# A hybrid decoder step on eight cores: attention scores as pairs of 64-row matmuls on keys and queries kept as laid out

## The chip, the cores and the metric

One Trainium2 chip, all eight of its cores, one program on each. The cores do not talk to each other: each works on its own 256 of the 2048 prompt positions, and on its own one of the eight decode samples. The metric is the device time of one execution in microseconds, taken on the slowest core; smaller is better. The inner names below are those of the five engines: PE (TensorE), DVE (VectorE), ACT (ScalarE), POOL (GpSimd) and SP (SyncE, which here issues most of the DMAs).

## The reference, cut to what matters

One layer of a decoder. The part that the change touches is the differential attention of four heads: every head has two halves c of queries and keys, 64 wide each, two softmaxes, and their difference weighs the values.

```
def _diff_attend(q, k, v, q_pos, k_pos, lam):
    s = jnp.einsum('bqhcd,bkhcd->bhcqk', q, k, preferred_element_type=jnp.float32) * (D_HEAD_QK ** -0.5)
    dist = (q_pos[:, None] - k_pos[None, :]).astype(jnp.float32)
    bias = -_alibi_slopes()[:, None, None] * dist
    s = jnp.where(dist >= 0, s + bias[:, None], -jnp.inf)
    p = jax.nn.softmax(s, axis=-1)
    p = p[:, :, 0] - lam * p[:, :, 1]
    return jnp.einsum('bhqk,bkhd->bqhd', p.astype(v.dtype), v)
```

Around it stand the input projection (with a short convolution and a linear recurrence), the output projection, and a SwiGLU feed-forward layer. All of it is float32.

## The kernel before, in words

The program has three blocks, with a barrier of all engines between them.

**Projection** (`projection`). Eight groups of 256 positions are projected, tile after tile, in the order of the list TILES. A float32 product is made of three matmuls on values that were split into a rounded part (hi) and the rest (lo): hi·hi, lo·hi and hi·lo. In the last group, after the tiles of the recurrence ("x", "g"), come four query tiles ("q"), two value tiles ("v") and one tile for the sample ("s"). PE writes each into one of three PSUM banks, ACT copies them out (L519 to L536), and keys and values are stored to DRAM (kz, vz).

**Attention** (`attention`). Eight steps s: head h = s // 2, and 128 of the core's 256 queries. In a step the scores of 128 queries against 2048 keys are made for both halves c, in two stretches ck of 1024 keys: four units of 128x1024 scores. The scores lie in two PSUM buffers SB of two banks each.

- PE makes a unit by `score` (L1054), four 128-row matmuls of 512 columns. To have 128 rows out of 64-wide halves, the keys stand twice: the rounded part in partitions 0 to 63 and the rest in partitions 64 to 127 (`k_st`, in the tensor sb_w_hi), and the query stands twice as well. One matmul with the rounded query then gives q_hi·k_hi + q_hi·k_lo, the other with q_lo the rest. Unit r uses SB[r % 2], so unit r is written while unit r-1 is read.
- DVE reads a unit by `reduce` (L1227), which adds the position bias and takes the running minimum. ACT makes the exponentials of a half (`exps`, L1156), DVE divides and subtracts (`combine`: reciprocal L1235, ratio L1236, two halves of the weighted difference L1240, a diagonal L1244), PE transposes the result (`turn`, L1065), ACT copies it out of PSUM (`copies`, L1165) and PE weighs the values of the head before (`weigh`, L1077).
- The doubled layout has to be made. `load_k` (L125) loads each half of a head's keys twice from DRAM, four DMAs of 512 KB a head into one buffer `kraw`, which is sb_raw; the next head's load waits until the split of the one before is done. ACT rounds a half (`round_k`, L146, 128x2048), and `low_k` (L153) subtracts in partitions 64 to 127: on DVE for head 0, on POOL for heads 1 to 3. `load_q` (L115) copies a head's queries on chip into both partition halves, `round_q` (L132) and `low_q` (L138) split them, one head at a time: head 0 in the projection, the others within the attention.
- POOL has besides the sample's own attention: it gathers its pages, multiplies (L1017) and adds up (L1025).

**Channel mixing** (`channel_mixing`): output projection and feed-forward layer. The change leaves it alone.

The order within each engine is written out by hand. In a step DVE does the four reads of step s+1, a split of queries now and then, and then `combine(s)`. PE does the second two units of step s+1, half the weighing of the head before, the first two units of step s+2, and `turn(s)`.

The projection's last ACT work stands in the same queue as the splits: after the first "v" tile ACT does `round_k` of head 1, and only then copies out the second "v" tile and the "s" tile. PE's last matmuls of the block (L461) and the barrier wait for these.

Of the kernel before, what the change touches and what calls it, by code (L numbers as in the profile page):

```python
# [128 lines left out]
def round_q(act, mods, h, to):  # L129

    act.wait_ge(mods["q_in"], 16 * 4 * (h + 1))
    act.activation(to[:], mods["qraw"], ACT.Copy, scale=SCALE / SLOPE[h]).then_inc(mods["q_rounded"], 1)  # L132


def low_q(dve, mods, h, hi, lo):

    dve.wait_ge(mods["q_rounded"], h + 1)
    dve.scalar_tensor_tensor(out=lo[:], in0=mods["qraw"], scalar=SCALE / SLOPE[h], in1=hi[:].bitcast(F32),  # L138
                             op0=ALU.mult, op1=ALU.subtract).then_inc(mods["q_split"], 1)


def round_k(act, mods, h, *halves):

    for c in halves:
        act.wait_ge(mods["k_in"][c], 16 * 2 * (h + 1))
        act.activation(mods["k_st"][h % 2][:, c, :], mods["kraw"][:, c, :], ACT.Copy).then_inc(mods["k_rounded"], 1)  # L146


def low_k(e, mods, h, *halves):
    for c in halves:  # L150
        e.wait_ge(mods["k_rounded"], 2 * h + c + 1)
        k_st, kraw = mods["k_st"][h % 2], mods["kraw"]
        e.tensor_tensor(k_st[DH:P, c, :], kraw[DH:P, c, :], k_st[DH:P, c, :].bitcast(F32), ALU.subtract  # L153
                        ).then_inc(mods["k_split"], 1)


def projection(nc, mods, io):

    with ExitStack() as ctx:  # L159
# [58 lines left out]
        q_raw_in, d_in, k_rounded, k_split = (mods[n] for n in ("q_in", "d_in", "k_rounded", "k_split"))  # L218
# [19 lines left out]
        def _(sy):  # L238
# [226 lines left out]
        def _(act):  # L465
# [1439 lines left out]
```

## Time and profile before

| what | us |
|---|---|
| median of 3 runs (from 822.49 to 826.16) | 824.66 |
| the profiled execution, its own time | 821.88 |
| span of its slowest core (core 3), which the profile shows | 820.1 |
| spans of the eight cores | 804.2 to 820.1 |
| core 3: DVE's first instruction in the attention block | 448.6 |
| core 3: DVE's last instruction in the attention block | 564.1 |

| engine | busy us of 820.1 |
|---|---|
| PE | 702.0 |
| DVE | 528.0 |
| ACT | 404.8 |
| POOL | 344.6 |

A time in the trace is counted from the start of the span. Of core 3's 820 us the attention takes 115.5, so its steps are read one by one in the timelines, engine by engine. A timeline row has the start, the duration, the engine, the line of the kernel, the operation, what it writes and reads, and in brackets how long the engine stood idle before it and who ended that.

### The profile page before, as it was taken

To read this page: it belongs to the slowest core of one execution; us is meant where nothing else is said; L and a number is where in the kernel's file an instruction comes from. 1 tells how busy PE (TensorE), PEld (TensorE's weight loads), DVE (VectorE), ACT (ScalarE), POOL (GpSimd) and SP (SyncE) were. 2 spreads that over 40 slices of the span, in tenths; PEclk is the share of its full clock that TensorE was granted. 3 is DMA by queue.
4 is the path that set the end of the run, shared out by engine and by line. 5 is a ranking of instruction groups with operands and counts; after the bars stand their busy time and mean duration, and the time that the engine had idled before them with its cause. 6 is when DMAs were issued, how large, how long until landed. Compare 5 with 4: busy or idle time off the path is not lost. (4 is left out here: it accounts for less than half of the span.)

```text
span 820.1 us, 12471 instructions; the slowest of 8 cores (804.2 to 820.1 us)
## 1 busy us (share of the span) xinstructions
PE 702.0 (86%) x5003; PEld 640.6 (78%) x5003; DVE 528.0 (64%) x734; ACT 404.8 (49%) x666; POOL 344.6 (42%) x172
## 2 busy tenths in 40 slices
PE   1668698779999999998993777799879999999994
PEld 0358588678989898888981556688869999999994
DVE  0424758697889797979470799972464887762003
ACT  0243582626564646463742664655554554555421
POOL 1235023051423323104001575423445999988842
PEclk9988899889999999999997897999979999999997
DMA  8857620415151506045669966064971666555401
GB/s 204 245 187 202 204 78 20 141 45 172 42 166 40 187 26 194 14 142 131 178 56 119 232 173 161 6 206 143 292 285 33 203 205 205 175 167 173 129 1 52
DMA packets 55869, 115.47 MB, mean 141 GB/s; under 512 B 9217, under 2 KB 32513, under 8 KB 54402
## 3 DMA queue, kind: packets, MB, share of 16 engines
q1 hardware_dynamic: 45042, 102.85, 44.1%
q10 hardware_dynamic: 10128, 9.72, 4.2%
q0 software_dynamic: 640, 2.10, 0.9%
q8 instruction: 40, 0.66, 0.3%
q14 instruction: 19, 0.16, 0.1%
HBM read 103.08 MB, written 10.52 MB: 139 GB/s over the span
## 5 line engine op out<-in xcount | busy, mean ns | idle before, releaser
L1463 PE MATMUL c_tile<-sb_h_hi,sb_w_hi 128*128 128x260 f32 (+1 forms) x416 | 121.7, 293 | 8.1 <-DVE sb_h_lo L1698 6.0
L329 POOL TENSOR_TENSOR a_sq<-sb_x 128x1024 f32<-128x1024 f32 (+1 forms) x16 | 36.5, 2284 | 200.2 <-DMA sb_x<-xT 172.3
L1463 PE MATMUL c_tile<-sb_h_lo,sb_w_hi 128*128 128x260 f32 (+1 forms) x416 | 119.8, 288 | 0.0
L1395 POOL TENSOR_TENSOR sb_w_o_lo<-sb_raw,sb_w_hi 128x1024 fp32r<-128x1024 f32 (+1 forms) x34 | 81.2, 2407 | 32.8 <-ACT sb_w_hi L1561 32.8
L418 PE MATMUL a_proj<-a_h_hi,sb_w_hi 128*128 128x256 f32 (+1 forms) x320 | 92.3, 288 | 0.0
L418 PE MATMUL a_proj<-a_h_hi,a_w_lo 128*128 128x256 f32 (+1 forms) x320 | 90.9, 284 | 0.0
L418 PE MATMUL a_proj<-a_h_lo,sb_w_hi 128*128 128x256 f32 (+1 forms) x320 | 90.8, 284 | 0.0
L1463 PEld LDWEIGHTS c_tile<-sb_h_hi,sb_w_hi 128*128 128x128 f32 x416 | 80.7, 194 | 9.9 <-issue 6.4
L1395 POOL TENSOR_TENSOR c_w_lo<-c_raw,sb_w_hi 128x1024 fp32r<-128x1024 f32 (+1 forms) x33 | 80.2, 2452 | 14.5 <-ACT sb_w_hi L1561 14.5
L418 PE MATMUL a_proj<-sb_h_hi,sb_w_hi 128*128 128x256 f32 x256 | 76.1, 297 | 11.1 <-DVE sb_h_lo L795 5.8
L1463 PEld LDWEIGHTS c_tile<-sb_h_lo,sb_w_hi 128*128 128x128 f32 x416 | 80.7, 194 | 0.2
L418 PE MATMUL a_proj<-sb_h_lo,sb_w_hi 128*128 128x256 f32 x256 | 74.8, 292 | 0.0
L418 PE MATMUL a_proj<-sb_h_hi,a_w_lo 128*128 128x256 f32 x256 | 74.5, 291 | 0.0
L1736 DVE SCALAR_TENSOR_TENSOR c_ft<-c_zu,c_zb,c_sg 128x256 f32<-128x256 f32 (+1 forms) x44 | 67.3, 1568 | 3.1 <-ACT c_sg L1620 2.5
L1463 PE MATMUL c_tile<-sb_h_hi,sb_w_o_lo 128*128 128x260 f32 (+1 forms) x224 | 64.8, 289 | 0.0
L153 POOL TENSOR_TENSOR sb_w_hi<-sb_raw,sb_w_hi 64x2048 fp32r<-64x2048 f32 x6 | 27.6, 4619 | 81.6 <-POOLq L159 65.4
L418 PEld LDWEIGHTS a_proj<-a_h_lo,sb_w_hi 128*128 128x128 f32 x320 | 61.3, 192 | 0.4
L418 PEld LDWEIGHTS a_proj<-a_h_hi,sb_w_hi 128*128 128x128 f32 x320 | 61.0, 191 | 0.6 <-ACT a_gr L528 0.2
L418 PEld LDWEIGHTS a_proj<-a_h_hi,a_w_lo 128*128 128x128 f32 x320 | 61.2, 191 | 0.0
L418 PEld LDWEIGHTS a_proj<-sb_h_hi,sb_w_hi 128*128 128x128 f32 x256 | 51.6, 202 | 12.2 <-DVE sb_h_lo L795 6.0
L1463 PE MATMUL c_tile<-sb_h_hi,c_w_lo 128*128 128x260 f32 (+1 forms) x192 | 54.7, 285 | 0.0
L1656 DVE RECIPROCAL c_rstd<-c_rstd 128x258 f32<-128x258 f32 x4 | 7.1, 1765 | 72.8 <-ACT c_rstd L1568 72.8
(283 smaller groups left out, 2042.1 us busy)
## 6 DMA issues: line engine op xcount, KB each, us to landing
sb_raw<-w_ada SPq DMA_DIRECT2D x40, 512.0 KB, 6.6
sb_raw<-w_in SPq DMA_DIRECT2D x20, 512.0 KB, 6.2
sb_x<-xT SPq DMA_DIRECT2D x9, 1024.0 KB, 8.7
sb_raw<-kz SPq DMA_DIRECT2D x16, 512.0 KB, 9.0
sb_raw<-w_gate SPq DMA_DIRECT2D x12, 512.0 KB, 4.4
sb_raw<-w_up SPq DMA_DIRECT2D x12, 512.0 KB, 4.5
c_raw<-w_gate SPq DMA_DIRECT2D x10, 512.0 KB, 4.8
c_raw<-w_up SPq DMA_DIRECT2D x10, 512.0 KB, 4.6
```

Source lines behind the costliest of these rows:

```text
L153: e.tensor_tensor(k_st[DH:P, c, :], kraw[DH:P, c, :], k_st[DH:P, c, :].bitcast(F32), ALU.subtract).then_inc(mods["k_split"], 1)
L329: link(pool.tensor_tensor(sq[:, :, 0:W], xh, xh, ALU.mult))
L418: mm = pe.matmul(o, a, b, start=k == t == 0, stop=k == KT - 1 and t == 2)
L1395: return e.tensor_tensor(w_lo(n)[:, 0:size(n)], raw(n), w_hi(n)[:, 0:size(n)].bitcast(F32), ALU.subtract)
L1463: mm = pe.matmul(to[:, 0:W], a[:, f], b[:, k, 0:W], start=first and k == ks[0] and t == 0, stop=last and k == ks[-1] and t == 2)
L1656: dve.reciprocal(rstd[:], rstd[:]).then_inc(inverted, 1)
L1736: dve.scalar_tensor_tensor(out=ft[:, f % 2, a:b], in0=zu[:, f % 2, a:b], scalar=zb[:, 1, f % 2, t:t + 1], in1=sg[:, f % 2, a:b], op0=ALU.a ...
```

## The change

Keys and queries stay as the projection lays them out: the two halves c of a head in partitions 0 to 63 and 64 to 127. `load_k` becomes one DMA of 1 MB a head, into one of two buffers (h % 2), and waits only for the split of two heads before. `round_k` and `low_k` become one instruction each a head, over all 128 partitions; `low_k` of head 1 moves from POOL in the attention to DVE in the projection. `load_q` is gone: ACT rounds each query tile right behind its evacuation, and DVE subtracts, for all four heads within the projection.

`score(s, ck)` now makes both halves c of a stretch at once: for each 512 keys the three products q_hi·k_hi, q_hi·k_lo and q_lo·k_hi, each as a pair of 64-row matmuls, rows 0 to 63 into SB[0] and rows 64 to 127 into SB[1]. It waits until both reads of the pair before are done. DVE reads in the order of the stretches, and the first half of `combine(s)` moves in between the second and the third read of step s+1; the other half (`combine_rest`) stays behind the fourth.

```diff
-def load_k(e, mods, io, h, *halves):
-    for c in halves:
-        if h:
-            e.wait_ge(mods["k_split"], 2 * (h - 1) + c + 1)
-        for part in range(2):
-            e.dma_start(mods["kraw"][DH * part:DH * (part + 1), c, :], io["kz"][h, DH * c:DH * (c + 1), :]
-                        ).then_inc(mods["k_in"][c], 16)
+def load_k(e, mods, io, h):
+    if h >= 2:
+        e.wait_ge(mods["k_split"], h - 1)
+    e.dma_start(mods["kraw"][:, h % 2, :], io["kz"][h]).then_inc(mods["k_in"][h % 2], 16)
...
-            load_k(sy, mods, io, 0, 0, 1)
-            sy.wait_ge(evacuated, TILE_AT[LASTG, "q", 0] + 1)
-            load_q(sy, mods, 0)
+            load_k(sy, mods, io, 0)
+            load_k(sy, mods, io, 1)
...
-            load_k(sy, mods, io, 1, 0, 1)
...
+                    if kind == "q":
+                        act.wait_ge(evacuated, n + 1)
+                        act.activation(mods["q_hi"][:, i, :], q_sb[:, i, 0:OWN], ACT.Copy, scale=SCALE / SLOPE[i]
+                                       ).then_inc(mods["q_rounded"], 1)
...
-            def score(s, u):
+            def score(s, ck):
...
-                if r >= 2:
-                    pe.wait_ge(reduced, r - 1)
+                if p:
+                    pe.wait_ge(reduced, 2 * p)
                 for t in range(WIDE // CUT):
                     k0 = WIDE * ck + CUT * t
-                    for i, q in enumerate((q_hi, q_lo)):
-                        mm = pe.matmul(SB[r % 2][:, CUT * t:CUT * (t + 1)], q[h % 2][:, c, qt * P:(qt + 1) * P],
-                                       k_st[h % 2][:, c, k0:k0 + CUT], start=i == 0, stop=i == 1)
+                    for i, (q, k) in enumerate(((q_hi, k_hi), (q_hi, k_lo), (q_lo, k_hi))):
+                        for c in range(2):
+                            rows = slice(DH * c, DH * (c + 1))
+                            mm = pe.matmul(SB[c][:, CUT * t:CUT * (t + 1)], q[rows, h, qt * P:(qt + 1) * P],
+                                           k[h % 2][rows, k0:k0 + CUT], start=i == 0, stop=i == 2)
...
-                    act.wait_ge(reduced, 4 * s + 2 * c + 2)
+                    act.wait_ge(reduced, 4 * s + c + 3)
...
-                        if u == 1 and s and not odd and h + 1 < NH:
-                            low_q(dve, mods, h + 1, q_hi[(h + 1) % 2], q_lo[(h + 1) % 2])
-                if s == 0:
-                    low_q(dve, mods, 1, q_hi[1], q_lo[1])
-                combine(s)
+                        if u == 1:
+                            combine(s)
...
+                combine_rest(s)
```

**ACT at the end of the projection.** sb_q<-a_proj copies a query tile out, sb_h_hi<-sb_q and sb_h_hi<-sb_kout round queries, sb_w_hi<-sb_raw rounds keys, a_vout and a_rows are the last two tiles. Before:

```order
L530 ACTIVATE sb_q<-a_proj 128x258 x2
L663 DMA q_row<-sb_q 128x4x1
L665 DMA k_row<-sb_k_new 128x4x1
L668 ACT_TABLE_LOAD
L668 ACTIVATE sb_y_mix<-sb_y_mix 128x1032
L132 ACTIVATE sb_h_hi<-sb_kout 128x512
L671 ACTIVATE sb_h_hi<-sb_y_mix 128x4x258
L534 ACTIVATE a_vout<-a_proj 128x512
L545 DMA vz<-a_vout 128x512
L146 ACTIVATE sb_w_hi<-sb_raw 128x2048 x2
L534 ACTIVATE a_vout<-a_proj 128x512
```

And now:

```order
L502 ACTIVATE sb_q<-a_proj 128x258
L627 ACTIVATE sb_h_hi<-sb_q 128x256
L639 DMA q_row<-sb_q 128x4x1
L641 DMA k_row<-sb_k_new 128x4x1
L644 ACT_TABLE_LOAD
L644 ACTIVATE sb_y_mix<-sb_y_mix 128x1032
L646 ACTIVATE sb_h_hi<-sb_y_mix 128x4x258
L506 ACTIVATE a_vout<-a_proj 128x512
L517 DMA vz<-a_vout 128x512
L121 ACTIVATE sb_w_hi<-sb_raw 128x2048
L506 ACTIVATE a_vout<-a_proj 128x512
```

The rounding of queries stands right behind each query tile, and between the two value tiles one rounding of head 1's keys is left of two; its load is now issued right behind head 0's.

**DVE in a step of the attention.** The ISA rows with 128x1024 are the reads, L1240 (now L1211 and L1195) the halves of the weighted difference. The reads of step 2 and `combine(1)`, before:

```order
L1227 ISA sb_s_last,b_mx<-b_score,sb_x 128x1024
L1227 ISA b_mx 128x1
L1227 ISA sb_s_last,b_mx<-b_score,sb_x,b_mx 128x1024
L1227 ISA b_mx 128x1
L1227 ISA sb_s_last,b_mx<-b_score,sb_x 128x1024
L1227 ISA b_mx 128x1
L1227 ISA sb_s_last,b_mx<-b_score,sb_x,b_mx 128x1024
L1227 ISA b_mx 128x1
L1235 RECIPROCAL b_rec<-b_sums 128x2
L1236 SCALAR_TENSOR_TENSOR b_ratio<-b_sums,b_rec,sb_neglam 128x1
L1240 SCALAR_TENSOR_TENSOR b_s<-b_s,b_ratio 128x1024 x2
L1244 TENSOR_SCALAR b_diag<-sb_ident,b_rec 128x128
```

And now:

```order
L1188 ISA sb_s_last,b_mx<-b_score,sb_x 128x1024
L1188 ISA b_mx 128x1
L1206 RECIPROCAL b_rec<-b_sums 128x2
L1207 SCALAR_TENSOR_TENSOR b_ratio<-b_sums,b_rec,sb_neglam 128x1
L1211 SCALAR_TENSOR_TENSOR b_s<-b_s,b_ratio 128x1024
L1188 ISA sb_s_last,b_mx<-b_score,sb_x,b_mx 128x1024
L1188 ISA b_mx 128x1
L1188 ISA sb_s_last,b_mx<-b_score,sb_x,b_mx 128x1024
L1188 ISA b_mx 128x1
L1195 SCALAR_TENSOR_TENSOR b_s<-b_s,b_ratio 128x1024
L1199 TENSOR_SCALAR b_diag<-sb_ident,b_rec 128x128
```

The first row is the second read of the step. Reciprocal, ratio and the first half of the difference now lie between the second and the third read, while PE writes the next pair of units.

**PE in a step of the attention.** b_score is a score matmul, b_turn a transpose, b_o the weighing. One stretch between two weighings, now:

```order
L1026 MATMUL b_score<-sb_w_hi,sb_h_hi 128x512 x4
L1026 MATMUL b_score<-sb_w_hi,sb_h_lo 128x512 x2
L1026 MATMUL b_score<-sb_w_hi,sb_h_hi 128x512 x4
L1026 MATMUL b_score<-sb_w_hi,sb_h_lo 128x512 x2
L1049 MATMUL b_o<-b_p_t,b_v 128x256 x8
L1026 MATMUL b_score<-sb_w_hi,sb_h_hi 128x512 x4
L1026 MATMUL b_score<-sb_w_hi,sb_h_lo 128x512 x2
L1026 MATMUL b_score<-sb_w_hi,sb_h_hi 128x512 x4
L1026 MATMUL b_score<-sb_w_hi,sb_h_lo 128x512 x2
L1037 MATMUL b_turn<-sb_ident,sb_s_last 128x128 x16
```

A step has 24 score matmuls of 64 rows, in two groups of twelve, where it had 16 of 128 rows in four groups of four; the places of weighing and transposes are the same.

## Rows read from the trace of the kernel before

**Rows 1.** PE timeline, core 3: last matmul of the last tile, then the turn.
```profile
434.56 0.40 PE L418 MATMUL a_proj<-a_w_v,a_h_lo 128*2 128x512 f32 x1
447.36 0.58 PE L461 MATMUL a_norm<-sb_ident,a_rows 2*128 2x2 f32 x4 [12.40 <-ACT a_rows L536]
```
**Rows 2.** ACT timeline, core 3: head 1's key roundings and the second value tile.
```profile
438.56 1.91 ACT L146 ACTIVATE sb_w_hi<-sb_raw 128x2048 fp32r<-128x2048 f32 x1 [11.26 <-DMA sb_raw<-kz]
443.91 1.91 ACT L146 ACTIVATE sb_w_hi<-sb_raw 128x2048 fp32r<-128x2048 f32 x1 [3.44 <-DMA sb_raw<-kz]
445.73 0.58 ACT L534 ACTIVATE a_vout<-a_proj 128x512 f32<-128x512 f32 x1
```
**Rows 3.** Timeline of SP's DMA issues, core 3: head 0's key loads.
```profile
397.52 2.66 SPq L125 DMA_DIRECT2D sb_raw<-kz  x4
```
**Rows 4.** ACT timeline, core 3: head 0's two key roundings.
```profile
412.85 3.71 ACT L146 ACTIVATE sb_w_hi<-sb_raw 128x2048 fp32r<-128x2048 f32 x2
```
**Rows 5.** PE timeline, core 3: score matmuls close together, and further apart later.
```profile
454.30 0.39 PE L1054 MATMUL b_score<-sb_w_hi,sb_h_lo 128*128 128x512 f32 x1
...
454.76 0.40 PE L1054 MATMUL b_score<-sb_w_hi,sb_h_lo 128*128 128x512 f32 x1
...
463.22 0.63 PE L1054 MATMUL b_score<-sb_w_hi,sb_h_hi 128*128 128x512 f32 x1
463.65 0.63 PE L1054 MATMUL b_score<-sb_w_hi,sb_h_lo 128*128 128x512 f32 x1
```
**Rows 6.** DVE timeline, core 3: reads of scores, two half differences, the last instruction.
```profile
450.94 1.22 DVE L1227 CUSTOM_DVE_ANT_0 b_s<-b_score,sb_x 128x1024 f32<-128x1024 f32 x1 [2.17 <-PE b_score L1054]
...
453.76 1.22 DVE L1227 CUSTOM_DVE_ANT_0 b_s<-b_score,sb_x 128x1024 f32<-128x1024 f32 x1
...
455.20 1.28 DVE L1227 CUSTOM_DVE_ANT_0 b_s<-b_score,sb_x,b_mx 128x1024 f32<-128x1024 f32 x1 [0.21 <-PE b_score L1054]
...
462.75 2.48 DVE L1240 SCALAR_TENSOR_TENSOR b_s<-b_s,b_ratio 128x1024 f32<-128x1024 f32 x2
...
465.35 1.21 DVE L1227 CUSTOM_DVE_ANT_0 sb_s_last<-b_score,sb_x 128x1024 f32<-128x1024 f32 x1
...
498.37 1.21 DVE L1227 CUSTOM_DVE_ANT_0 b_s<-b_score,sb_x 128x1024 f32<-128x1024 f32 x1
...
525.45 1.21 DVE L1227 CUSTOM_DVE_ANT_0 b_s<-b_score,sb_x 128x1024 f32<-128x1024 f32 x1
...
564.12 0.17 DVE L1283 COPY o_mix<-b_o_s 128x8 f32<-128x8 f32 x1
```
**Rows 7.** DVE timeline, core 3: a split of queries and two half differences.
```profile
480.52 6.16 DVE L138 SCALAR_TENSOR_TENSOR sb_h_lo<-sb_kout,sb_h_hi 128x512 fp32r<-128x512 f32 x1
...
518.59 6.74 DVE L1240 SCALAR_TENSOR_TENSOR b_s<-b_s,b_ratio 128x1024 f32<-128x1024 f32 x2
```
**Rows 8.** POOL timeline, core 3: product, a key split, sums, head 3's key splits.
```profile
480.48 5.65 POOL L1017 TENSOR_TENSOR b_kp<-b_kp,b_qb 128x2560 f32<-128x2560 f32 x1 [3.03 <-DMA b_kp<-cache_k,sb_page_rows]
486.21 4.89 POOL L153 TENSOR_TENSOR sb_w_hi<-sb_raw,sb_w_hi 64x2048 fp32r<-64x2048 f32 x1
491.19 8.52 POOL L1025 TENSOR_TENSOR b_kp<-b_kp 128x1280 f32<-128x1280 f32 x6
...
514.00 9.05 POOL L153 TENSOR_TENSOR sb_w_hi<-sb_raw,sb_w_hi 64x2048 fp32r<-64x2048 f32 x2 [6.71 <-ACT sb_w_hi L146]
```
**Rows 9.** PE timeline, core 3: weighing and transposes of one step.
```profile
529.58 3.61 PE L1077 MATMUL b_o<-b_p_t,b_v 128*128 128x256 f32 x16
...
535.40 1.03 PE L1065 MATMUL b_turn<-sb_ident,sb_s_last 128*128 128x128 f32 x8
536.78 1.12 PE L1065 MATMUL b_turn<-sb_ident,sb_s_last 128*128 128x128 f32 x8 [0.34 <-ACT b_p_t L1165]
```
**Rows 10.** PE timeline, core 3: sixteen matmuls on 32-column strips, early in the projection.
```profile
20.30 1.08 PE L99 MATMUL a_spare<-sb_raw,a_c 128*32 128x128 f32 x16 [0.27 <-DMA sb_raw<-w_ada]
```
**Rows 11.** DVE timeline, core 7: the first read that needs the second bias table.
```profile
444.93 1.23 DVE L1227 CUSTOM_DVE_ANT_0 b_s<-b_score,b_dist 128x1024 f32<-128x1024 f32 x1 [7.62 <-DMA b_dist<-dist]
```

More of the change, by code:

```diff
@@ L108, in modulation_turn, with round_k, low_k @@
     return mm
-def load_q(e, mods, h):
-    for c in range(2):
-        for part in range(2):
-            e.dma_start(mods["qraw"][DH * part:DH * (part + 1), c, :], mods["q"][DH * c:DH * (c + 1), h, 0:OWN]
-                        ).then_inc(mods["q_in"], 16)
-def load_k(e, mods, io, h, *halves):
-    for c in halves:
-        if h:
-            e.wait_ge(mods["k_split"], 2 * (h - 1) + c + 1)
-        for part in range(2):
-            e.dma_start(mods["kraw"][DH * part:DH * (part + 1), c, :], io["kz"][h, DH * c:DH * (c + 1), :]
-                        ).then_inc(mods["k_in"][c], 16)
[L129 to L154, printed above, removed]
+def load_k(e, mods, io, h):
+    if h >= 2:
+        e.wait_ge(mods["k_split"], h - 1)
+    e.dma_start(mods["kraw"][:, h % 2, :], io["kz"][h]).then_inc(mods["k_in"][h % 2], 16)
+def round_k(act, mods, h):
+    act.wait_ge(mods["k_in"][h % 2], 16 * (h // 2 + 1))
+    act.activation(mods["k_hi"][h % 2], mods["kraw"][:, h % 2, :], ACT.Copy).then_inc(mods["k_rounded"], 1)
+def low_k(e, mods, h):
+    e.wait_ge(mods["k_rounded"], h + 1)
+    e.tensor_tensor(mods["k_lo"][h % 2], mods["kraw"][:, h % 2, :], mods["k_hi"][h % 2].bitcast(F32), ALU.subtract
+                    ).then_inc(mods["k_split"], 1)
 def projection(nc, mods, io):
@@ L217, in projection @@
         k_out, v_out, row_out, done_out = mods["k_out"], mods["v_out"], mods["row_out"], mods["done_out"]
[L218 removed]
+        d_in, k_rounded, k_split = (mods[n] for n in ("d_in", "k_rounded", "k_split"))
         h0_rounded, h0_split, mod_dve = sem("h0_rounded"), sem("h0_split"), sem("mod_dve")
@@ L892, in _ @@
                                      ).then_inc(y_done, 1)
-            low_q(dve, mods, 0, mods["q_hi"][0], mods["q_lo"][0])
+            for h in range(1, NH):
+                low_q(h)
+            low_k(dve, mods, 1)
             dve.wait_ge(y_rounded, 1)
@@ L1118, in sample @@
                     mm.then_inc(s_o, 1)
-            for u in range(4):
-                score(0, u)
-            for u in range(2):
-                score(1, u)
+            for ck in range(2):
+                score(0, ck)
+            score(1, 0)
             for s in range(STEPS):
                 h, odd = divmod(s, QT)
-                for u in range(2):
-                    if s + 1 < STEPS:
-                        score(s + 1, 2 + u)
+                if s + 1 < STEPS:
+                    score(s + 1, 1)
                 for u in range(2):
@@ L1135, in _ @@
                         sample(h - 1)
-                for u in range(2):
-                    if s + 2 < STEPS:
-                        score(s + 2, u)
+                if s + 2 < STEPS:
+                    score(s + 2, 0)
                 if s == STEPS - 1:
@@ L1237, in combine @@
                                               in1=mods["neglam"][:], op0=ALU.mult, op1=ALU.mult))
-                for i in range(2):
+                for i in range(1):
                     ks = slice(WIDE * i, WIDE * (i + 1))
```

97 lines of the change are left out of this document (45 added, 52 removed).

## The prediction

> **What bounds the kernel now.** The chain of waits of the page ends in the channel mixing, where the change does nothing; so I read core 3, the slowest, at the two places that the diff touches, first PE's timeline where it stands still, then who ended that. Between the last matmul of the projection and the turn of the sample's row PE stands still for 12.40 us, and ACT ends it [rows 1]. ACT itself waits for DRAM: between the two value tiles it rounds head 1's keys, and the two halves come late, after waits of 11.26 and 3.44 us; only then is the second value tile copied out [rows 2]. This load is late because it shares the buffer with head 0, whose splits must be done first. Head 0's own 2 MB, issued at 397.52 [rows 3], were there when ACT got to them at 412.85: no wait stands in that row [rows 4].
>
> In the attention the reader is to see three limits that take turns. In the first two steps it is the pass from a read to the next write of the buffer and back. In the middle it is POOL: DVE's query split at 480.52 ends at 486.68, just after POOL's product does (486.13), and the half differences at 518.59 take 6.74 us where two undisturbed ones take 2.48 [rows 6 to 8]. From step 4 on it is PE: sixteen matmuls of 0.23 us [rows 5] are 3.7, weighing 3.6 and transposes about 2.5 [rows 9], some 10 us a step in which DVE waits. The attention is 115.5 us, from 448.6 to 564.1.
>
> **The change part by part.** The profiled execution took 821.88 us, 2.8 under the median of 824.66; the sum is made against the former, and the forecast of the median is shifted by 2.8.
>
> *End of the projection.* Both heads' keys are now issued where head 0's were, 1 MB each: together the 2 MB that were in time by 412.85. ACT gets to head 1 at about 427 (438.56 less the wait of 11.26), so both waits of rows 2 go, and one of two roundings of 1.91. Then ACT waits for PE: the sample's tile ends at 434.96, its copy takes some 0.6 like the 0.58 of rows 2, and the turn starts at about 435.9 instead of 447.36: **-11.5**. The cover: DVE now splits head 1 in the projection, after 429.2; 2048 elements a partition are two half differences in length, 2.5 us, and the last split of the block 1.2 more, so it ends near 433, still under PE. ACT rounds four query tiles (half a microsecond each, and a wait for its own copy each), less one rounding of 1.9: it stays ahead of PE's tiles. On SP the four query copies and three of four key DMAs a head go; nothing is queued behind them that is needed earlier.
>
> *One pair of units.* A read takes 1.2 us (455.20 less 453.76 holds one and a gap of 0.21). A buffer freed at 453.76 is read again at 455.20: 1.44 us for four matmuls and the way there and back. If the two matmuls of a pair run at the same time, a unit has six slots of 0.23 instead of four matmuls, so 1.9 us. That they do is not in this trace for rows. The nearest row is of strips of columns: sixteen float32 matmuls of 128 columns take 1.08 us [rows 10], where weighing pays 3.61 for sixteen of 256 columns [rows 9], so 1.8 one after another; they overlap. The bounds of a slot are 0.23 (fully side by side) and 0.46 (one after another); I take 0.23.
>
> *Steps 0 and 1*, 450.94 to 465.35 before, 14.4 us [rows 6]. Now PE may write only after both reads of the pair before. Eight reads are 9.6; four passes of 1.9 are no longer hidden behind reads, and the combine's halves lie inside them: 17.2, **+2.8**. The first scores have two slots more, but PE comes from 1 us of idleness and not 12.4: nothing.
>
> *Steps 2 and 3*, 465.35 to 498.37 before, 33.0 us. Step 2 now needs four reads and two passes, 8.6; step 3 is PE's, 9.6 (below). POOL's product, one split (about 4.8 for twice the partitions) and the sums remain, so DVE's work between tensors in SBUF still waits for POOL's instructions. Before, all of it fell into that stretch; now no query split does. The cost is between nothing and 14.8 (then nothing is won here). About two or three groups begin beside instructions of some 5 us and wait half of one: I take 6.5. So 24.7, **-8.3**.
>
> *Steps 4 and 5*, 498.37 to 525.45 before, 27.1 us. PE's step is now 2.8 for scores, 3.6, 2.5, and about 0.7 for passes between engines: 9.6. Head 3's key split is one instruction of about 4.8 instead of 9.05 with a wait of 6.71 before it [rows 8]; ACT rounds it a step earlier. PE may still wait some 1 us for it: 20.2, **-6.9**.
>
> *Steps 6 and 7 and the end*, 38.7 us before. PE gives back 0.9 in a step, but ACT's exponential of the first half starts only behind the third read and not the second, and the last transposes wait for ACT: **+1.5**.
>
> *Clock and mode.* Where PE had stood still, score matmuls followed one another at 0.43 instead of 0.23 [rows 5], the lower of its two levels, 1.2 against 2.4 GHz. With one pair of buffers PE waits in steps 0 to 3. A unit at the low level is 1.2 us longer: nothing to 7 us for the first six units; I take **+2.5**, since POOL's stretch hides some.
>
> The Trainium skill ("TensorEngine Tiling (Array Packing)", Tiling Modes, Key Properties) says against this change that another tiling mode drains the engine. A matmul lasts 0.40 and the next starts 0.23 after it [rows 5], so a drain would cost at most 0.17, 5.4 us over the 32 changes of mode; by that rule the result would be at most 810. No row here shows it.
>
> Sum: -11.5 + 2.8 - 8.3 - 6.9 + 1.5 + 2.5 = **-19.9**. 821.9 - 19.9 = 802.0, on the median **805 us**; with the bounds of POOL and clock between 797 and 811.
>
> **Rivals.**
> - *The two matmuls of a pair run one after another.* Then a unit is 1.4 us longer, at four passes in steps 0 and 1, two in step 2, and eight units of PE's steps 3 to 6: 14 x 1.4 = 19.6, so 824 at full clock. With PE at the low level in the first six units it is 12 x 0.2 = 2.4 more for each, less the 2.5 already counted: 836. About 829 in the middle, slower. It decides at a slot of 0.47 us, where the sum is nothing. For it: no row with 64 rows. Against it: rows 10.
> - *They overlap in part.* Each matmul brings its own load of weights, two in a slot now. At 0.30 a slot, a third of the way, it is 14 x 6 x 0.07 = 5.9 us: 811. Against it: rows 10 again. The Trainium skill ("TensorE: Matmul & The Clock Gate", Part 3) gives 3.07 times for four strips of rows; at the same loss a pair would take 0.30.
> - *PE idles into the low level, or the second bias table is late.* Core 7, which came to the attention early, waited 7.62 us for that table [rows 11]; now all come early, and step 1 starts about as late as there. Against it: half the key bytes are gone. 4 us of the table and 3 of the clock more: 812.
> - *The stop at the end of the projection stays*, because head 1's keys still come late: 805 + 11.5 = 816. Against it: rows 4.
>
> **How the numbers follow.** Forecast 0.68, partial overlap 0.10, clock or table 0.07, the stop stays 0.03, one after another 0.12. The range reaches from 797 past the middle rivals to 818; it leaves out most of the serial case (0.10), a gain beyond 797 and a piece of the middle rivals, some 0.18 together. Faster by over 0.5% (under 820.5; about what a measurement of this kernel can tell from no change) holds all but the serial case, 0.88; of that 0.05 lies within 0.5% and 0.07 above.
>
> **What would show it.** PE's idle time before the turn falls from 12.40 to about 1. Two score matmuls of 64 rows start nearly together, twelve in about 1.6 us; if they start 0.23 apart throughout, the first rival holds. DVE waits about 0.3 us before the third read and some 0.5 us or more before the first one. Steps 0 and 1 are longer than before, 2 and 3 shorter by about 8, 4 and 5 by about 7. An attention over 112 us on the slowest core would make the forecast wrong, even if the time came out.

## The result: 1.5% faster, 12 us where 20 were forecast

The changed kernel takes 814.24 us (median of 10 runs, 807.35 to 860.81), the one before 823.42 (10 runs, 818.83 to 826.16). The ratio is 0.9851, 95% interval 0.9814 to 0.9888: some 12 us less, where the forecast was 19.9. Comparisons leave out executions in which some cores ran at a lower granted clock than the rest (the medians, which differ by 9.2 us, do not); in the profiled execution of the changed kernel these were cores 2 and 3 (0.907 and 0.916, the others 0.938 to 0.949), so its rows are shown from core 6 and its means are over the other six cores.

PE's timeline on core 6 (start, duration, engine, line, operation, count; in brackets the idle time before it and who ended it):

```profile
432.77 0.40 PE L390 MATMUL a_proj<-a_w_v,a_h_lo 128*2 128x512 f32 x1
433.84 0.41 PE L433 MATMUL a_norm<-sb_ident,a_rows 2*128 2x2 f32 x4 [0.68 <-ACT a_rows L508]
...
455.63 1.22 PE L1026 MATMUL b_score<-sb_w_hi,sb_h_hi 64*128 64x512 f32 x4 [2.68 <-DVE b_mx L1188]
...
458.49 1.75 PE L1037 MATMUL b_turn<-sb_ident,b_s 128*128 128x128 f32 x7
...
478.27 3.72 PE L1049 MATMUL b_o<-b_p_t,b_v 128*128 128x256 f32 x16
481.92 0.73 PE L1026 MATMUL b_score<-sb_w_hi,sb_h_hi 64*128 64x512 f32 x4
482.49 0.39 PE L1026 MATMUL b_score<-sb_w_hi,sb_h_lo 64*128 64x512 f32 x2
482.72 0.62 PE L1026 MATMUL b_score<-sb_w_hi,sb_h_hi 64*128 64x512 f32 x4
483.19 0.40 PE L1026 MATMUL b_score<-sb_w_hi,sb_h_lo 64*128 64x512 f32 x2
483.51 1.09 PE L1037 MATMUL b_turn<-sb_ident,sb_s_last 128*128 128x128 f32 x8
...
503.69 0.73 PE L1026 MATMUL b_score<-sb_w_hi,sb_h_hi 64*128 64x512 f32 x4 [2.38 <-issue]
```

Against [rows 1], the stop before the turn is down from 12.40 to 0.68 us (0.68 on core 3 too). Against [rows 5], twelve matmuls of 64 rows take six slots of 0.23 us and 0.21 more: from 481.92 to the transposes at 483.51 is 1.59 us. The same twelve take 2.86 at 455.63, behind an idle time of 2.68. And at 503.69, in step 5, PE stands still for 2.38 us.

DVE on core 6, the first reads of steps 0 to 4 and 6, the third of step 0 and the two operations that took longest, against [rows 6]:

```profile
436.96 1.23 DVE L1188 CUSTOM_DVE_ANT_0 b_s<-b_score,sb_x 128x1024 f32<-128x1024 f32 x1 [1.79 <-PE b_score L1026]
...
441.89 1.28 DVE L1188 CUSTOM_DVE_ANT_0 b_s<-b_score,sb_x,b_mx 128x1024 f32<-128x1024 f32 x1 [2.55 <-PE b_score L1026]
...
447.50 1.22 DVE L1188 CUSTOM_DVE_ANT_0 b_s<-b_score,b_dist 128x1024 f32<-128x1024 f32 x1 [3.11 <-PE b_score L1026]
...
455.40 6.38 DVE L1195 SCALAR_TENSOR_TENSOR b_s<-b_s,b_ratio 128x1024 f32<-128x1024 f32 x1
...
461.90 1.21 DVE L1188 CUSTOM_DVE_ANT_0 sb_s_last<-b_score,sb_x 128x1024 f32<-128x1024 f32 x1
...
474.17 1.21 DVE L1188 CUSTOM_DVE_ANT_0 b_s<-b_score,b_dist 128x1024 f32<-128x1024 f32 x1
...
483.63 1.22 DVE L1188 CUSTOM_DVE_ANT_0 b_s<-b_score,sb_x 128x1024 f32<-128x1024 f32 x1 [1.36 <-PE b_score L1026]
...
500.12 4.55 DVE L1195 SCALAR_TENSOR_TENSOR b_s<-b_s,b_ratio 128x1024 f32<-128x1024 f32 x1
...
505.53 1.22 DVE L1188 CUSTOM_DVE_ANT_0 b_s<-b_score,sb_x 128x1024 f32<-128x1024 f32 x1 [0.66 <-PE b_score L1026]
```

POOL beside it, against [rows 8]:

```profile
455.05 5.65 POOL L989 TENSOR_TENSOR b_kp<-b_kp,b_qb 128x2560 f32<-128x2560 f32 x1 [4.49 <-DMA b_kp<-cache_k,sb_page_rows]
465.56 4.75 POOL L127 TENSOR_TENSOR sb_w_hi<-sb_raw,sb_w_hi 128x2048 fp32r<-128x2048 f32 x1 [4.86 <-ACT sb_w_hi L121]
...
492.78 0.95 POOL L984 DMA_INDIRECT b_kp<-cache_v,sb_page_rows  x1 [0.30 <-issue]
499.05 4.54 POOL L127 TENSOR_TENSOR sb_w_hi<-sb_raw,sb_w_hi 128x2048 fp32r<-128x2048 f32 x1 [5.32 <-DMA b_kp<-cache_v,sb_page_rows]
```

Three things are to be seen. The waits of 2.55 and 3.11 us in steps 0 and 1 lie in the same stretch as the 2.86 us units. The half difference at 455.40 ends at 461.78, about its own time of 1.28 behind the end of POOL's product (460.70). And head 3's split ends at 503.59, 0.10 before PE's 503.69: that is what PE waited for. POOL had stood behind its four gathers of values, for whose data it waits 5.32.

The windows of steps 0 and 1, 2 and 3, 4 and 5 on core 6 (stretch, its length, busy time of each engine with instructions, then the granted clock as a share of full speed, DMA share, GB/s):

```profile
436.96:461.90 24.94, 13.11 (x57) 9.11 (x58) 17.74 (x21) 9.35 (x10) 9.61 (x5) 0.59 0.80 237
461.90:483.63 21.73, 16.77 (x91) 12.33 (x92) 18.77 (x28) 13.56 (x16) 13.02 (x7) 0.84 0.10 41
483.63:505.53 21.90, 18.75 (x116) 14.13 (x117) 20.02 (x31) 14.74 (x20) 8.53 (x5) 0.99 0.33 97
```

The table has the mean of each step over the cores: eight of the kernel before, six of the changed one (0, 1, 4 to 7). It is worked out from the DVE timelines, from the first read of a step to that of the next; "attention" is from DVE's first instruction of the block to its last.

| us | s0 | s1 | s2 | s3 | s4 | s5 | s6 | attention |
|---|---|---|---|---|---|---|---|---|
| before | 7.7 | 9.4 | 12.1 | 20.2 | 10.1 | 16.7 | 9.7 | 117.8 |
| changed | 11.0 | 12.5 | 14.8 | 10.6 | 9.6 | 12.9 | 10.0 | 113.9 |

Steps 0 to 3 give 0.5 us together (49.4 to 48.9), steps 4 and 5 give 4.4. DVE starts the attention at 440.4 on the mean of eight cores before and at 434.6 now, 5.8 earlier. Before, four cores stood still for 5.2 to 5.8 us ahead of the turn and four for 10.4 to 14.7; core 3, which the prediction read, is one of the latter. These four were also the slowest of that execution (812.1 to 820.1 us, the others 804.2 to 808.7).

POOL's chain for the sample has moved as well. Its product starts 34.7 us after DVE starts the attention before, on the mean, and 24.0 us after it now: half of head 2's key split (4.52 us on core 3) stood ahead of the gathers and now stands behind the product, and the load of values that POOL waits for has landed by 13.4 us after the attention's start on core 3, not 18.6. So the product lies in step 3 on all eight cores before, and now begins in step 1 on four of the six cores and in step 2 on the other two.

### The profile page after: what moved, and what is told of

Same layout as the page of the kernel before. It is cut to its first block and busy times, and to the rows that moved or that the text cites. A ratio compares the mean times of both kernels' runs of the same rounds, so it can differ in the third digit from the quotient of the medians.

```text
span 824.0 us, 12542 instructions; the slowest of 8 cores (792.6 to 824.0 us)
## 1 busy us (share of the span) xinstructions
PE 707.0 (86%) x5067; PEld 645.1 (78%) x5067; DVE 515.7 (63%) x734; ACT 397.9 (48%) x662; POOL 325.0 (39%) x168
## 5 line engine op out<-in xcount | busy, mean ns | idle before, releaser
L1430 PE MATMUL c_tile<-sb_h_hi,sb_w_hi 128*128 128x260 f32 (+1 forms) x416 | 127.6, 307 | 6.2 <-DVE sb_h_lo L1665 5.5
L1430 PE MATMUL c_tile<-sb_h_lo,sb_w_hi 128*128 128x260 f32 (+1 forms) x416 | 124.9, 300 | 0.0
L1430 PEld LDWEIGHTS c_tile<-sb_h_hi,sb_w_hi 128*128 128x128 f32 x416 | 88.2, 212 | 8.3 <-issue 5.6
L1362 POOL TENSOR_TENSOR c_w_lo<-c_raw,sb_w_hi 128x1024 fp32r<-128x1024 f32 (+1 forms) x33 | 77.9, 2379 | 31.0 <-ACT sb_w_hi L1528 31.0
L1430 PEld LDWEIGHTS c_tile<-sb_h_lo,sb_w_hi 128*128 128x128 f32 x416 | 88.4, 213 | 0.3
L390 PE MATMUL a_proj<-sb_h_hi,sb_w_hi 128*128 128x256 f32 x256 | 75.5, 295 | 10.7 <-DVE sb_h_lo L770 5.9
L1430 PE MATMUL c_tile<-sb_h_hi,sb_w_o_lo 128*128 128x260 f32 (+1 forms) x224 | 68.1, 304 | 0.0
L1703 DVE SCALAR_TENSOR_TENSOR c_ft<-c_zu,c_zb,c_sg 128x256 f32<-128x256 f32 (+1 forms) x44 | 58.5, 1370 | 2.7 <-ACT c_sg L1587 2.1
L1430 PE MATMUL c_tile<-sb_h_hi,c_w_lo 128*128 128x260 f32 (+1 forms) x192 | 56.8, 296 | 0.0
L390 PEld LDWEIGHTS a_proj<-sb_h_lo,sb_w_hi 128*128 128x128 f32 x256 | 50.9, 199 | 0.3
```

The lines of the kernel that those rows point to most:

```text
L390: mm = pe.matmul(o, a, b, start=k == t == 0, stop=k == KT - 1 and t == 2)
L1362: return e.tensor_tensor(w_lo(n)[:, 0:size(n)], raw(n), w_hi(n)[:, 0:size(n)].bitcast(F32), ALU.subtract)
L1430: mm = pe.matmul(to[:, 0:W], a[:, f], b[:, k, 0:W], start=first and k == ks[0] and t == 0, stop=last and k == ks[-1] and t == 2)
L1703: dve.scalar_tensor_tensor(out=ft[:, f % 2, a:b], in0=zu[:, f % 2, a:b], scalar=zb[:, 1, f % 2, t:t + 1], in1=sg[:, f % 2, a:b], op0=ALU.a ...
```

## The experiments

All are edits of the changed kernel; their ratios are to the kernel before, as the 0.9851 is. The theory: the pairs run side by side, and what is missing went to the lower clock in steps 0 and 1, to POOL's instructions and to head 3's split. The rival: PE's time is mostly hidden, and the gain is that of the projection's end. Steps in us, means over eight cores (six for e1 and e11):

| run | s0 | s1 | s2 | s3 | s4 | s5 | s6 | attention |
|---|---|---|---|---|---|---|---|---|
| e1_split3_early | 10.5 | 10.6 | 16.9 | 10.6 | 11.6 | 9.5 | 9.8 | 112.6 |
| e2_one_after_another | 10.5 | 11.6 | 16.1 | 10.2 | 9.6 | 13.5 | 10.2 | 114.7 |
| e3_keys1_late | 11.3 | 11.2 | 16.0 | 10.7 | 9.6 | 12.6 | 10.1 | 114.1 |
| e4_combine_whole | 11.0 | 13.0 | 18.2 | 10.5 | 10.5 | 11.4 | 10.1 | 117.5 |
| e5_same_rows | 16.2 | 16.2 | 15.4 | 13.4 | 12.3 | 12.7 | 12.5 | 135.2 |
| e6_no_product | 11.1 | 10.5 | 11.2 | 9.7 | 9.8 | 13.6 | 10.1 | 109.5 |
| e7_filled_clock | 8.8 | 8.6 | 17.6 | 10.9 | 10.2 | 12.6 | 9.9 | 111.3 |
| e8_release_each | 8.7 | 8.7 | 16.7 | 11.6 | 9.5 | 13.9 | 10.0 | 112.2 |
| e9_slices | 10.8 | 10.5 | 10.7 | 11.6 | 10.2 | 15.1 | 10.2 | 112.0 |
| e10_dve_splits | 10.8 | 11.3 | 15.3 | 9.9 | 11.2 | 9.4 | 9.8 | 110.7 |
| e11_all_three | 9.2 | 8.8 | 14.8 | 11.1 | 11.3 | 9.3 | 9.7 | 106.7 |

Each row of the table is one execution. e2 and e3 leave the attention's work as it was, and still differ from the changed kernel by up to 1.3 us in step 1 or 2 and by 0.8 in the attention; smaller differences there say nothing. The 95% intervals of the ratios of e1, e6, e8, e9 and e10 overlap that of the changed kernel, so what these edits are worth is read from the steps and not from the time.

**What the pairs are worth.** First the order was changed:

```
-                    for i, (q, k) in enumerate(((q_hi, k_hi), (q_hi, k_lo), (q_lo, k_hi))):
-                        for c in range(2):
+                    for c in range(2):
+                        for i, (q, k) in enumerate(((q_hi, k_hi), (q_hi, k_lo), (q_lo, k_hi))):
```

> The order of the twelve matmuls of a unit alone: for each 512 columns the three of the first 64 rows, then the three of the second, so that neighbours share their rows. Theory (the two matmuls of a pair run side by side, and nothing else in the change pays for the scores): twelve matmuls take 2.8 us at full clock instead of 1.6, steps 3 and 4 go from 9.5 to some 12, and the kernel is 15 to 22 us slower than the changed one, 827 to 834, so slower than the kernel before. Rival (PE's time in the steps is mostly hidden behind DVE and POOL): under 8 us slower.

Ratio 0.987 (0.9815 to 0.9925): no difference. PE's timeline there, core 6:

```profile
478.57 0.74 PE L1026 MATMUL b_score<-sb_w_hi,sb_h_hi 64*128 64x512 f32 x4
479.14 0.41 PE L1026 MATMUL b_score<-sb_w_hi,sb_h_lo 64*128 64x512 f32 x2
479.38 0.64 PE L1026 MATMUL b_score<-sb_w_hi,sb_h_hi 64*128 64x512 f32 x4
479.84 0.41 PE L1026 MATMUL b_score<-sb_w_hi,sb_h_lo 64*128 64x512 f32 x2
480.18 3.72 PE L1049 MATMUL b_o<-b_p_t,b_v 128*128 128x256 f32 x16
```

The program issues two hi matmuls and one lo of the first rows, then the same of the second; the trace has four hi and then two lo, in 1.61 us. So the second rows' matmuls did not wait for the first rows' that stood before them, and the run says nothing on the pairs' worth. The next one uses the first 64 rows for both (the second half's scores are left out):

```
-                            rows = slice(DH * c, DH * (c + 1))
+                            rows = slice(0, DH)
```

> The run with the other order did not part the pairs: the trace shows the second 64 rows' matmuls starting beside the first's all the same, so that it said nothing on what this is worth. Here all twelve matmuls of a unit use the first 64 rows (queries and keys of the first half; the second half's scores are left out, the first half's stand in their place), so that none can run beside another. Theory (side by side is worth 1.2 to 1.4 us a unit): twelve take 2.8 us at full clock, steps 3 and 4 go from 10.6 and 9.6 to about 12, steps 0 and 1 from 23.5 together to 28 or more, and the kernel takes 828 to 835, slower than before. Rival (PE's time is mostly hidden): under 820.

```profile
489.69 1.19 PE L1026 MATMUL b_score<-sb_w_hi,sb_h_hi 64*128 64x512 f32 x4
490.73 0.62 PE L1026 MATMUL b_score<-sb_w_hi,sb_h_lo 64*128 64x512 f32 x2
491.19 1.08 PE L1026 MATMUL b_score<-sb_w_hi,sb_h_hi 64*128 64x512 f32 x4
492.10 0.63 PE L1026 MATMUL b_score<-sb_w_hi,sb_h_lo 64*128 64x512 f32 x2
492.66 1.09 PE L1037 MATMUL b_turn<-sb_ident,sb_s_last 128*128 128x128 f32 x8
```

A unit takes 2.97 us instead of 1.59 (PE, core 3), the attention 21.3 us more, the kernel 831.91 us: ratio 1.0099 (1.0061 to 1.0137), slower than before. Without the pairs running side by side the change would be a loss of 1%; the rival falls.

**The end of the projection.** Head 1's keys at the old place:

```
-            load_k(sy, mods, io, 1)
...
             sy.dma_start(io["h_sample"], hsamp[:]).then_inc(done_out, 16)
+            sy.wait_ge(k_split, 1)
+            load_k(sy, mods, io, 1)
```

> Head 1's keys are issued where the kernel before issued them, behind the sample's state and a wait for head 0's split; the rest as in the changed kernel. Theory (the early issue ends the stop at the end of the projection, 5 us on four cores and 10 to 15 on the others): PE stands still for 5 to 15 us before the turn again, and the kernel is 7 to 10 us slower than the changed one, 819 to 822. Rival (one load of 1 MB instead of 2 is in time even there, so the smaller load did it): PE's idle time stays under 3 us and the time is the same.

Ratio 0.985 (0.9807 to 0.9892): the same time. PE stood still before the turn for 0.68 us on five cores and for 2.08, 3.61 and 7.00 on the others. On core 2, the worst, ACT still waited for the keys:

```profile
434.89 1.91 ACT L121 ACTIVATE sb_w_hi<-sb_raw 128x2048 fp32r<-128x2048 f32 x1 [12.07 <-DMA sb_raw<-kz]
```

So a load of 1 MB in one DMA, instead of 2 MB in four, does most of it; the earlier issue takes away what was left on three cores, which the kernel's time doesn't show.

**The weighted sum in two parts.** Put back in one piece:

```
                         reduce(s + 1, u)
-                        if u == 1:
-                            combine(s)
...
-                else:
-                    combine(s)
+                combine(s)
                 combine_rest(s)
```

> Both halves of the weighted sum stand behind the four reads of the next step, as in the kernel before; the rest as in the changed kernel. Theory (from step 3 on PE is the bound, and its transposes wait for the sum if this comes later): each of the steps 3 to 6 is 1 to 3 us longer, the kernel 5 to 10 us slower than the changed one, 817 to 822. Rival (weighing and scores give PE enough to do until the later sum): no difference, or 1 to 2 us faster, since the end of the step no longer waits behind the second pair of reads.

Ratio 0.9895 (0.9856 to 0.9933) against 0.9851; the intervals overlap. The attention is 3.6 us longer, 3.4 of it in step 2; steps 4 and 6 are longer by 0.9 and 0.1, step 5 is shorter by 1.5. The half in the middle is worth 2 to 3 us of the attention (e2 and e3 have 16.1 and 16.0 in step 2 as well), mostly where POOL stands in the way and not, as expected, by 1 to 3 us in each of PE's steps; the kernel's time doesn't settle it.

**The clock.** Six matmuls of 128 rows into a bank that nobody reads, ahead of the wait of units 1 to 6:

```
+                if 0 < p <= 6:
+                    for _ in range(6):
+                        pe.matmul(OB[:], q_hi[:, 0, 0:P], q_hi[:, 0:2, :], start=True, stop=True)
                 if p:
                     pe.wait_ge(reduced, 2 * p)
```

> Six matmuls of 128 rows and 512 columns, whose result nobody reads, go ahead of each wait of PE for a buffer in units 1 to 6 (steps 0 to 2), into the bank of the weighing. Theory (PE's short waits there leave it at the lower clock level, and a pass takes 3.1 us instead of 2.0): the score matmuls start 0.23 apart there, steps 0 and 1 fall from 11.0 and 12.5 to about 9 and 10.5, the kernel is 3 to 5 us faster than the changed one, 808 to 810. Rival (the clock is not what they wait for, or the added matmuls take the time that they give): steps 0 and 1 at 11 and 12.5 or longer, no gain.

Windows on core 7, steps 0 and 1 and the stretch behind them:

```profile
435.88:452.68 16.80, 12.90 (x73) 8.36 (x73) 12.72 (x21) 7.02 (x7) 4.42 (x4) 1.00 1.05 237
452.68:480.00 27.32, 18.99 (x98) 13.70 (x98) 25.31 (x25) 13.79 (x19) 18.53 (x9) 0.81 0.39 117
```

The granted clock of steps 0 and 1 is 1.00 (2.4 GHz), not 0.59, and they take 17.3 us on the mean, not 23.6: 16.8 on seven cores, 21.0 on core 0, which waits 4.59 for the bias table. Some 4.5 are the clock's: in the changed kernel cores 5 and 7, where POOL's product holds nothing up in these steps, take 21.4 and 21.1. Another 2 are that product, which holds up an operation of step 1 on cores 0, 1 and 6 (14.4 to 14.7 us). But step 2 is 2.8 longer here, as the product now begins there on all eight cores, and the attention gains only 2.6. The runs give no ratio.

**The single pair of buffers.** Each half's buffer released by its own read:

```
+                order = [(t, i, c) for c in C for t in T for i in I] if p <= 5 else [(t, i, c) for t in T for i in I for c in C]
+                for n, (t, i, c) in enumerate(order):
+                    if p and n == order.index((0, 0, c)):
+                        pe.wait_ge(reduced, 2 * p - 1 + c)
...
+                    if t == T[-1] and i == 2:
+                        mm.then_inc(scored[c], 1)
```

> Each half's buffer is released by its own read and each half's scores have their own semaphore; in units 0 to 5 PE does all six matmuls of the first half and then the six of the second, so that the first half is written while DVE reads the second. Theory (in steps 0 to 2 the two reads of a pair and PE's unit stand one behind the other since the change): the wait of 2.0 to 3.1 us before the first read of a pair falls to about 1, steps 0 and 1 from 23.5 us together to some 18, the kernel is 4 to 6 us faster than the changed one, 807 to 809. Rival (at the lower clock six matmuls take 2.6 us, longer than the read of 1.2 that hides them, and POOL sets step 2 anyway): the first steps gain under 2 us, and the whole nothing that can be measured.

Steps 0 and 1 take 17.4 us, with the clock at its lower level all through (0.50 on every core), although PE's idle times ahead of its units are only 0.28 to 0.49 us on core 7. Yet the ratio is 0.9842 (0.9796 to 0.9888): nothing that can be told. Step 2 has become longer, 16.7. DVE and POOL there, core 7:

```profile
466.77 4.86 DVE L1199 SCALAR_TENSOR_TENSOR b_s<-b_s,b_ratio 128x1024 f32<-128x1024 f32 x1
471.56 4.53 DVE L1203 TENSOR_SCALAR b_diag<-sb_ident,b_rec 128x128 f32<-128x128 f32 x1
476.01 1.21 DVE L1192 CUSTOM_DVE_ANT_0 b_s<-b_score,b_dist 128x1024 f32<-128x1024 f32 x1
```
```profile
464.91 5.64 POOL L990 TENSOR_TENSOR b_kp<-b_kp,b_qb 128x2560 f32<-128x2560 f32 x1 [7.63 <-DMA b_kp<-cache_k,sb_page_rows]
470.63 5.38 POOL L127 TENSOR_TENSOR sb_w_hi<-sb_raw,sb_w_hi 128x2048 fp32r<-128x2048 f32 x1
475.96 7.67 POOL L997 TENSOR_TENSOR b_kp<-b_kp 128x1280 f32<-128x1280 f32 x6
```

Two operations of DVE that take 1.28 and 0.28 us elsewhere end only with the POOL instruction beside them: at 471.63, 1.08 behind the product's end, and at 476.09, 0.08 behind the split's. What the early steps win, this place takes.

**POOL.** First its product and sums shrunk to one head and one row of the cache (the rest of the sample's scores is left out), then the same work cut up:

```
-            pool.tensor_tensor(kp[:], kp[:], qb[:].unsqueeze(1).broadcast_to((P, NPG + 1, NH * P)), ALU.mult
+            pool.tensor_tensor(kp[:, 0, 0:P], kp[:, 0, 0:P], qb[:, 0:P], ALU.mult
...
-                pool.tensor_tensor(prod[:, :, 0:n], prod[:, :, 0:n], prod[:, :, n:2 * n], ALU.add)
+                pool.tensor_tensor(prod[:, 0, 0:n], prod[:, 0, 0:n], prod[:, 0, n:2 * n], ALU.add)
```

> POOL's product and sums for the sample are done for a single head and row of the cache each (128 elements a partition; the rest of the sample's scores is left out), the gathers stay. Theory (DVE's work between tensors in SBUF waits for POOL's instructions in steps 1 and 2): step 2 falls from 14.8 on average to about 10, step 1 from 12.5 to about 11, the kernel is 5 to 7 us faster than the changed one, 805 to 808. Rival (DVE waits there for PE or for ACT's exponentials, and POOL is only busy at the same time): step 2 stays above 13, the time above 810.

Ratio 0.9811 (0.9756 to 0.9866); steps 1 and 2 fall from 27.3 to 21.7 us, the attention by 4.4. Head 2's split, which stays, still holds up a half difference (4.17 us on core 6).

```
+            for g in range(NPG + 1):
+                pool.tensor_tensor(kp[:, g, :], kp[:, g, :], qb[:], ALU.mult).then_inc(s_prod, 1)
...
+    n = 1 if h < 2 else 4
+    for i in range(n):
+        ks = slice(SEQ // n * i, SEQ // n * (i + 1))
```

> POOL's product is cut into five instructions of 512 elements a partition and its splits of heads 2 and 3 into four of 512 each; the work is the same. Theory (an operation of DVE between tensors in SBUF waits until the POOL instruction beside it ends, 4.5 to 5.7 us at a time): no such operation takes over 2.5 us beside them, step 2 falls from 14.8 on average to about 11 and step 1 from 12.5 to about 11.5, the kernel is 3 to 5 us faster than the changed one, 809 to 811 on the median of 814. Rival (DVE's operation waits for the whole row of POOL's instructions, one after another, or POOL is slower by as much): the long operations stay at 4.5 us or more, no gain.

All operations of DVE over 1.4 us between 436 and 510 us on core 3:

```profile
456.65 1.60 DVE L1199 SCALAR_TENSOR_TENSOR b_s<-b_s,b_ratio 128x1024 f32<-128x1024 f32 x1
463.17 2.38 DVE L1215 SCALAR_TENSOR_TENSOR sb_s_last<-sb_s_last,b_ratio 128x1024 f32<-128x1024 f32 x1
467.88 2.35 DVE L1199 SCALAR_TENSOR_TENSOR sb_s_last<-sb_s_last,b_ratio 128x1024 f32<-128x1024 f32 x1
470.16 2.93 DVE L1203 TENSOR_SCALAR b_diag<-sb_ident,b_rec 128x128 f32<-128x128 f32 x1
475.74 1.52 DVE L1215 SCALAR_TENSOR_TENSOR b_s<-b_s,b_ratio 128x1024 f32<-128x1024 f32 x1
491.29 1.45 DVE L1199 SCALAR_TENSOR_TENSOR b_s<-b_s,b_ratio 128x1024 f32<-128x1024 f32 x1
```

On this core none exceeds 2.93; on the others the longest is 4.01 (core 0), beside the first of the sums, which were not cut. Step 2 falls to 10.7. But head 3's split in four pieces, still behind the gathers, takes 5.93 us instead of 4.54, and PE waits 3.92 for it on core 3: step 5 is 15.1. Ratio 0.9803 (0.9757 to 0.985).

**Head 3's split.** Ahead of the gathers on POOL, then both late splits on DVE:

```
+            low_k(pool, mods, 3)
             pool.wait_ge(s_max, 1)
             gather(vp, "cache_v")
             pool.wait_ge(page_in, 16 * 2 * NPG)
-            low_k(pool, mods, 3)
```

> The only edit: POOL splits head 3's keys before it waits for the maximum of the sample's scores and gathers the values, not behind the gathers. Theory (PE's stop in step 5, 2.4 us on core 6 and 4.6 on core 3, is that split standing behind the gathers): step 5 falls from 12.3 (core 6) to about 10, and the kernel is 2 to 3 us faster than the changed one, 809 to 811 against 812. Rival (the split, now in step 3 or 4, holds up DVE's half differences there, and the time is given back): step 3 or 4 is longer by 2 to 4 us, no difference in the whole.

Ratio 0.9809 (0.9763 to 0.9854). Step 5 falls by 3.4 to 9.5, step 4 grows by 2.1: on core 3 the split at 493.08 holds a half difference of DVE for 3.93 us, and PE then waits 1.68 for DVE's reads. Both theories had a part, and 1.4 us are left.

```
-            low_k(pool, mods, 2)
...
-            low_k(pool, mods, 3)
...
                 combine_rest(s)
+                if s in (1, 3):
+                    low_k(dve, mods, 2 + s // 2)
```

> DVE, not POOL, splits the keys of heads 2 and 3, behind the weighted sums of steps 1 and 3. Theory (POOL's split of 4.5 to 5.4 us holds up one operation of DVE in step 2 or 3, and head 3's stands behind the gathers): DVE has 2.5 us more to do in each of two steps but one hold-up of 4.5 less in each; step 2 is 1 to 3 us shorter than 14.8, step 5 falls from 12.9 to about 10, step 4 grows by 1 at most, the kernel is 3 to 5 us faster than the changed one, 809 to 811. Rival (DVE waits for ACT's rounding with its reads queued behind): steps 2 and 4 grow by 2 to 4 us, no gain.

Ratio 0.9816 (0.9773 to 0.9858): step 5 is 9.4, step 4 11.2, step 2 as it was, the attention 3.2 shorter.

**Together.** The edits of e8, e10 and of e9's product:

> Together: each half's buffer released by its own read, the splits on DVE, the product in five instructions. Theory (each removes what the other only moved, since the early steps ran into POOL's product that comes at a fixed time): steps 0 to 3 fall from 49.0 us on average to about 40, steps 4 and 5 from 22.5 to about 20.5, the attention from 113.9 to 103 or so, the kernel to 802 to 805, 2.5% below the kernel before. Rival (the first steps only arrive earlier at the gathers that the sample's scores wait for, and wait there): steps 0 to 3 at 45 or more, the time above 808.

Ratio 0.9736 (0.9689 to 0.9783, from three executions), faster than the changed kernel by about 1.2%, intervals apart: this is the version to keep. The attention is 106.7 us, 7.2 shorter. Alone e8, e9 and e10 give 1.8, 1.9 and 3.2, together 6.9, so the gains add up; that each frees what the other had only moved, as the theory has it, is not shown. It is not the 103 expected, and steps 0 to 3, at 43.8, lie between the 40 of the theory and the 45 of the rival. Steps 2 and 3 still take 25.9: POOL's work stays (on core 2 its sums hold an operation of 0.28 for 2.92), and DVE has a split more (2.28).

## Why the prediction was right and wrong

**End of the projection, -11.5: right on the core that was read, not for the kernel.** Core 3 stands still 11.7 us less. But half of the cores had stood still for only 5.2 to 5.8 us. On the mean of eight cores 8.3 us of idle time go, and the start of the attention moves by 5.8: PE's last matmul of the projection ends 1.4 later in this execution (from 6.8 earlier to 10.1 later, core by core; why, the runs don't show), and 1.1 went where no term stood, on two cores. On core 1 the issue of a small store, behind which the block ends, took SP 4.47 us (5.21 on core 2, 0.34 on core 6):

```profile
432.01 0.33 SPq L272 DMA_DIRECT2D v_own<-a_vout  x1
432.39 4.47 SPq L273 DMA_DIRECT2D v_new<-a_rows  x1
437.27 0.38 SPq L950 DMA_DIRECT2D b_dist<-dist  x1
```

Why it took so long is open. The reason was half right: e3 shows that the smaller load does most, not the earlier issue.

**Pairs, 0.23 a slot: right.** Twelve matmuls take six slots; e5 puts the serial case at 20 us more, where the first rival had worked out 19.6 at full clock. The Trainium skill ("TensorEngine Tiling (Array Packing)", Tiling Modes, Key Properties) says that another tiling mode drains the engine. In the rows above the transposes start 0.32 us after the last pair, not 0.23, and the first two slots take 0.57 (481.92 to 482.49), not 0.46. That is at most 0.11 for a change of mode, an upper bound, as the first two slots of a unit take 0.54 behind idle time as well (435.16 on core 6). The Trainium skill gives 3.07 times for four strips ("TensorE: Matmul & The Clock Gate", Part 3); at the same loss a pair would take some 0.30, an estimate. Between 482.49 and 483.19 three slots take 0.70, so two strips of rows lose nothing there.

**Steps 0 and 1, 17.2, and the clock, +2.5: this step failed.** The 17.2 is right at full clock (16.8 on seven cores of e7). But the steps took 23.6. The clock stood at 0.59, which costs some 4.5 us by e7 against 2.5 in the sum; it fell behind PE's waits for two reads (2.68 us), which come back with every unit. That such waits are all that keeps it low is not shown: in e8 they are under 0.5 and it stays low. And POOL's product, for which only steps 2 and 3 had a term, adds 2 on the mean: it now starts 10.7 us earlier, in step 1 on some cores. "DVE waits about 0.3 us before the third read and some 0.5 us or more before the first one" were 2.55 and 3.11.

**Steps 2 and 3, 24.7: right in size (25.4), for the reason given.** POOL's instructions hold DVE (e6, e8, e9). What the sum had wrong is that the terms add: POOL's product starts when its gathers land, on the mean 24.0, 24.5 and 24.8 us after the attention's start in the changed kernel, e7 and e8, so time won in the early steps is waited for here.

**Steps 4 and 5, 20.2: too small, measured 22.5.** PE's step of 9.6 came out as 9.6. "PE may still wait some 1 us" for head 3's split was 2.4 us on core 6: POOL comes to it only behind the sample's gathers, an order that stands in the code and was not followed through POOL's queue.

**Steps 6, 7 and the end, +1.5:** from 39.2 to 40.1 on the mean, +0.9.

So the attention won 3.9 and not 8.4; on core 0 it took 119.2 us, over the 112 that the prediction had named as its own refutation. The range held with some luck: on the mean of the cores the sum missed by 5.7 us at the end of the projection and by 4.5 in the attention, and its upper side, laid out for the rivals, took that in. The slowest core also won more than the mean, for which no term stood: over the compared executions the mean of the eight spans falls from 813.4 to 802.7 us, the slowest span from 821.8 to 809.1. Of the rivals the third came nearest, for its clock part; the bias table was waited for on one core alone (3.86 us, core 4).

## What to carry to other kernels

A gain read on the slowest core belongs to that core: read the same wait on all of them before it enters a sum. A change that makes PE wait can cost its clock too, and time won ahead of work that starts by a transfer is not won; find what starts at a fixed time first. Where POOL and DVE both work in SBUF, the length of one POOL instruction set here how long the other was held (6.38 us on core 6; 4.01 at most in e9, with shorter pieces), so short pieces, or the work on DVE, are worth trying; gains that are too small to be told from nothing one by one may be told together.

## What was not expected of the hardware

Matmuls on the two halves of the rows go their own ways: with three of one half issued ahead of three of the other, both halves still start together (e2), and with six ahead of six, the second half's begin 1 us after the first's, before these are done, and run beside them. PE's timeline of e8, core 7:

```profile
438.28 1.19 PE L1027 MATMUL b_score<-sb_w_hi,sb_h_hi 64*128 64x512 f32 x2 [3.74 <-PEq L133]
439.27 0.62 PE L1027 MATMUL b_score<-sb_w_hi,sb_h_lo 64*128 64x512 f32 x1
439.27 1.47 PE L1027 MATMUL b_score<-sb_w_hi,sb_h_hi 64*128 64x512 f32 x4
```

And a DVE operation of 0.28 us was held for 4.53 by one POOL instruction, while reads out of PSUM beside POOL's split on core 6 (467.38, 468.59) kept to 1.28.
